# Modulation vectors of a two-block network: column sums by blockwise exchange and one narrow product

### What is the reference?

```python
def modulation(cond, w, b, n):
    m = jax.nn.silu(cond) @ w[:, :n * D_MODEL] + b[:n * D_MODEL]
    return jnp.split(m, n, axis=-1)

for i in range(DEPTH):
    sh, sc, gt = modulation(c_lat, w_ada[i], b_ada[i], 3)
    u = x * (1.0 + sc) + sh
    ...                               # mixer, residual, layer norm
```

### What was edited?

The eight transpositions of a half unit go. VectorE exchanges rows and columns of `macc` in blocks of 32 x 32 (`mod_turn`, L730 of the changed kernel), then reduces along 32 (`mod_part`, L735), which leaves `part` [128, 32]: for each band of 32 partitions the sums over that band. One product with `every32` ([128, 128], four identities of 32 side by side and one above the other) adds the four bands (L2236, 32 columns wide). VectorE takes the result from one bank in four small copies (L745, [32, 8] each) and adds the bias as before. `every32` is made once at the start by VectorE. A half unit now takes one use of the `TP` banks and not two, so the tables of uses are shorter, and the places at which the half units are finished move.

```diff
-    t += [("k", l, 0), ("qa", l, 0)] + [("m", l, 0, w, j) for w in range(2) for j in range(2)]
-    t += [("qa", l, c) for c in range(1, 4)] + [("lat", l, i) for i in range(3)]
+    t += [("k", l, 0), ("qa", l, 0), ("m", l, 0, 0), ("qa", l, 1), ("qa", l, 2), ("m", l, 0, 1), ("qa", l, 3)]
+    t += [("lat", l, i) for i in range(3)]
...
+        def mod_turn(dve, l, i, w):
+
+            dve.wait_ge(mod_sum, mod_done(l, i + 1))
+            nc.vector.transpose(macc[:, w, :], macc[:, w, :]).then_inc(once("sums_turned"), 1)
+
+        def mod_part(dve, n, w):
+
+            dve.wait_ge(once("sums_turned"), n)
+            nc.vector.tensor_reduce(part[:, n % 2, :], macc[:, w, :].rearrange("p (n j) -> p n j", j=32), AX.X, ALU.add)\
+                .then_inc(once("part_ready"), 1)
+
+        def mod_columns(dve, n, w, m, which, layer, c, scale):
...
-            for j, m in enumerate(turns):
-                dve.wait_ge(tp_ready, m)
-                nc.vector.tensor_reduce(msum[:, 4 * j:4 * j + 4], TP[(m - 1) % 2].rearrange("p a (c n) -> p (a c) n", n=P),
-                                        AX.X, ALU.add).then_inc(bank_free(m), 1)
+            dve.wait_ge(tp_ready, m)
+            for a in range(4):
+                rows = slice(32 * a, 32 * a + 32)
+                ins = nc.vector.tensor_copy(msum[rows, :], TP[(m - 1) % 2][rows, 0, a:32:4])
+            ins.then_inc(bank_free(m), 1)
+            turned(dve, m)
             mod_columns_from(msum, which, layer, c, scale)
...
+                mod_turn(dve, l, 0, 0)
                 lo()
-                mod_unit(0, 0)
+                mod_part(dve, 4 * l + 1, 0)
...
+                mod_turn(dve, l, 0, 1)
                 lo()
-                mod_unit(0, 1)
+                mod_part(dve, 4 * l + 2, 1)
                 lo()
+                mod_unit(0, 0)
                 copy_turned(("qa", l, 1), qaT[:, 2:4, :], AD ** -0.5)
                 copy_turned(("qa", l, 2), qaT[:, 4:6, :], AD ** -0.5)
                 mod()
                 lo()
+                mod_unit(0, 1)
...
+            def turn_sums(n, m):
+
+                pe.wait_ge(once("every32"), 4)
+                pe.wait_ge(once("part_ready"), n)
+                turned(pe, m - 2)
+                nc.tensor.matmul(TP[(m - 1) % 2][:, 0, 0:32], every32[:].rearrange("p a i -> p (a i)"), part[:, n % 2, :], start=True,
+                                 stop=True).then_inc(tp_ready, 1)
...
                 step(GA + 2)
+                step(GA + 3)
                 turn_unit(0, 0)
-                step(GA + 3)
-                turn_unit(0, 1)
                 step(GA + 4)
                 turn_qa(1)
                 turn_qa(2)
                 step(GA + 5)
+                turn_unit(0, 1)
...
-                if m == 11:
-                    turn_sums(0, 5, 1, [u.take()[1], u.take()[1]])
+                if m == 13:
+                    turn_sums(10, u.take()[1])
```

More of the change, by code:

```diff
@@ L163, in build @@
         ones_r = sb("ones_r", [P, P], F32R)
+        every32 = sb("every32", [P, 4, 32])
+        part = sb("part", [P, 2, 32])
         L = [ps(f"L{b}", [P, TT, COLS]) for b in range(2)]
@@ L1101, in _ @@
             z_uses = []
-            u.n += 6
+            u.n += 3
             def decay_abs(hd):
@@ L1411, in mod_unit @@
                 def mod_unit(i, w):
-                    mod_columns(dve, 2 * l + i, w, [TURN["m", l, i, w, j] for j in range(2)], 1 - w, 0, 8 * l + KT * i, i == 1)
+                    mod_columns(dve, 2 * l + i, w, TURN["m", l, i, w], 1 - w, 0, 8 * l + KT * i, i == 1)
                 def rope_k():
@@ L1506, in attention_layer @@
                         lo()
+                    dve.wait_ge(ident_loaded, 16)
+                    nc.vector.tensor_reduce(every32[:, 0, :], ident[:].rearrange("p (a i) -> p i a", a=4), AX.X, ALU.add)\
+                        .then_inc(once("every32"), 1)
+                    dve.wait_ge(once("every32"), 1)
+                    for a in range(1, 4):
+                        nc.vector.tensor_copy(every32[:, a, :], every32[:, 0, :]).then_inc(once("every32"), 1)
                     dve.wait_ge(silu_c, 1)
@@ L1601, in attention_layer @@
                         turn_x(l + 1, (8, 12, 16, 17).index(n))
+                    if n in (6, 10):
+                        mod_turn(dve, l, 1, (n - 6) // 4)
+                    if n in (7, 11):
+                        mod_part(dve, 4 * l + 3 + (n - 7) // 4, (n - 7) // 4)
                     if n in (10, 14):
@@ L1678, in _ @@
                 mod_ctx(n - 4)
+                if n == 31:
+                    mod_turn(dve, 0, 4, 0)
+                if n == 35:
+                    mod_part(dve, 9, 0)
             for n in range(SLOTS):
@@ L1684, in _ @@
                 if n == 2:
-                    mod_columns(dve, 4, 0, [u.take()[1], u.take()[1]], 2, 1, KT, True)
+                    mod_columns(dve, 4, 0, u.take()[1], 2, 1, KT, True)
                 mod_next(24 + n)
@@ L1694, in _ @@
                     mod_next(32 + k // 2)
+                if k == 1:
+                    mod_turn(dve, 0, 5, 1)
+                if k == 3:
+                    mod_part(dve, 10, 1)
             lo()
             mod_next(34)
-            mod_columns(dve, 5, 0, [u.take()[1], u.take()[1]], 2, 1, KT + 8, True)
             lo()
             mod_next(35)
+            mod_columns(dve, 5, 0, u.take()[1], 2, 1, KT + 8, True)
             KD, E = ar(12288, TT, 1024), ar(14336, 512)
@@ L1740, in beside_q @@
                 if n == 2:
-                    mod_columns(dve, 6, 0, [u.take()[1], u.take()[1]], 2, 1, 0, False)
+                    mod_columns(dve, 6, 0, u.take()[1], 2, 1, 0, False)
                 if n == 6:
@@ L2192, in _ @@
             pe.wait_ge(ident_loaded, 16)
-            def turn_sums(l, i, w, turns):
-                pe.wait_ge(mod_sum, mod_done(l, i + 1))
-                for j, m in enumerate(turns):
-                    turned(pe, m - 2)
-                    for c in range(4):
-                        a = 512 * j + P * c
-                        last = nc.tensor.transpose(TP[(m - 1) % 2][:, c // 2, P * (c % 2):P * (c % 2) + P], macc[:, w, a:a + P], ident[:])
-                    last.then_inc(tp_ready, 1)
+            def turn_sums(n, m):
[4 more added lines that the diff above has]
+                                 stop=True).then_inc(tp_ready, 1)
             def odd_columns():
@@ L2361, in turn_unit @@
                 def turn_unit(i, w):
-                    turn_sums(l, i, w, [TURN["m", l, i, w, j] for j in range(2)])
+                    turn_sums(4 * l + 2 * i + w + 1, TURN["m", l, i, w])
                 step(GA + 2)
+                step(GA + 3)
                 turn_unit(0, 0)
-                step(GA + 3)
-                turn_unit(0, 1)
                 step(GA + 4)
@@ L2561, in _ @@
                 if n == 2:
-                    turn_sums(0, 6, 0, [u.take()[1], u.take()[1]])
+                    turn_sums(11, u.take()[1])
                 if n == 4:
```

11 lines of the change are left out of this document (5 added, 6 removed).

### Where does the old version spend its time?

One profiled execution on the slowest core, in us unless ns is written; L12 is line 12 of the kernel. 1 busy time (PEld: TensorE's weight loads), 2 busy tenths in 40 slices (PEclk: granted clock), 3 DMA queues, 4 the chain that ended last, 5 costly groups with the idle time before them and its releaser, 6 DMA issues.

```text
span 1670.2 us, 23384 instructions
## 1 busy us (share of the span) xinstructions
PE 1643.7 (98%) x8638; PEld 1400.1 (84%) x8638; DVE 1343.9 (80%) x1772; ACT 899.7 (54%) x1348; POOL 157.4 (9%) x221
## 2 busy tenths in 40 slices
PE   9999999999999999999999999999999999999996
PEld 8888888888888888887877878888877879999985
DVE  6998778979987878787985788888876988867766
ACT  6447564445466654565853466666534374445532
POOL 1100000001100000011211110010101101110000
PEclk9999999999999999999999999999999999999998
DMA  9975555658855545789987964345859869887663
GB/s 328 323 251 176 176 166 164 207 193 292 289 172 173 187 145 182 270 284 331 358 282 235 295 226 136 130 138 182 317 185 341 311 217 293 275 269 261 240 203 111
DMA packets 113160, 388.86 MB, mean 233 GB/s; under 512 B 18252, under 2 KB 19164, under 8 KB 111676
## 3 DMA queue, kind: packets, MB, share of 16 engines
q1 hardware_dynamic: 74944, 268.99, 45.9%
q0 software_dynamic: 27824, 101.18, 19.8%
q10 hardware_dynamic: 10286, 17.25, 3.0%
HBM read 383.19 MB, written 4.19 MB: 232 GB/s over the span
## 4 chain that ended last, share of the span: by engine, by line
PE 93%; DVE 3%; DMA 2%; ACT 1%; issue 1%; DVEq 0%; ACTq 0%; SPq 0%
PE L L396 22%; PE L L397 22%; PE L L403 22%; PE L L442 4%; PE L L438 4%; PE L L436 4%; PE TP L534 3%; PE AB L2601 2%; PE AB L2301 1%; DMA stage<-in_w_stream 1%; PE TP L2314 1%; PE AB L2535 1%; PE AB L2617 1%; PE AB L2304 1%; PE AB L2327 1%
## 5 line engine op out<-in xcount | busy, mean ns | idle before, releaser
L317 ACT ACTIVATE wh<-stage 128x1024 fp32r<-128x1024 f32 x504 | 530.4, 1057 | 463.8 <-PE L L403 221.9
L338 DVE TENSOR_TENSOR wl<-stage,wh 128x1024 fp32r<-128x1024 f32 x504 | 612.8, 1221 | 203.3 <-ACT wh L317 201.8
L396 PE MATMUL L<-wh,xth 128*128 128x512 f32 (+1 forms) x1692 | 680.9, 402 | 1.9 <-DVE xtl L2026 1.3
L397 PE MATMUL L<-wh,xtl 128*128 128x512 f32 (+1 forms) x1692 | 659.0, 389 | 0.0
L403 PE MATMUL L<-wl,xth 128*128 128x512 f32 (+1 forms) x1692 | 454.0, 389 | 0.0
L396 PEld LDWEIGHTS L<-wh,xth 128*128 128x128 f32 x1692 | 318.2, 188 | 67.1 <-issue 3.2
L403 PEld LDWEIGHTS L<-wl,xth 128*128 128x128 f32 x1692 | 317.5, 188 | 66.4 <-DVE wl L338 1.0
L397 PEld LDWEIGHTS L<-wh,xtl 128*128 128x128 f32 x1692 | 318.5, 188 | 62.7 <-issue 2.4
L714 DVE SCALAR_TENSOR_TENSOR macc<-mstage,scols,macc 128x1024 f32<-128x1024 f32 x240 | 306.8, 1278 | 4.3 <-DMA mstage<-in_w_mod 3.8
L781 POOL DMA_DIRECT2D mstage<-in_w_mod x192 | 138.9, 724 | 1240.7 <-DVE macc L714 1044.5
L436 PE MATMUL L<-xth,wh 128*128 128x256 f32 x512 | 125.8, 284 | 0.0
(11 more groups left out here) (275 smaller groups left out, 1464.5 us busy)
## 6 DMA issues: line engine op xcount, KB each, us to landing
stage<-in_w_stream SPq DMA_DIRECT2D x504, 512.0 KB, 4.6
mstage<-in_w_mod POOLq DMA_DIRECT2D x192, 512.0 KB, 6.2
arena<-in_ctx ACTq DMA_DIRECT2D x1, 2048.0 KB, 9.2
x_kept<-X ACTq DMA_DIRECT2D x4, 512.0 KB, 10.3
X<-x_kept ACTq DMA_DIRECT2D x1, 2048.0 KB, 8.3
arena<-in_b_ada ACTq DMA_DIRECT2D x2, 1024.0 KB, 9.1
arena<-in_ln_g ACTq DMA_DIRECT2D x2, 1024.0 KB, 8.8
X<-in_x SPq DMA_DIRECT2D x3, 512.0 KB, 8.1
```

The costliest lines, as they stand in the source:

```text
L317: nc.scalar.activation(wh[:, s % SPLITS].rearrange("p a b -> p (a b)"), stage[:, s % RING, :], ACT.Copy).then_inc(hi_ready, 1)
L338: nc.vector.tensor_tensor(wl[:, s % SPLITS].rearrange("p a b -> p (a b)"), stage[:, s % RING, :], wh[:, s % SPLITS].rearrange("p a b -> p ...
L396: nc.tensor.matmul(dst[:, t, 0:width], xh, w, start=start and k == 0, stop=False, skip_group_check=True)
L397: nc.tensor.matmul(dst[:, t, 0:width], xl, w, start=False, stop=False, skip_group_check=True)
```

### How long did it take before?

| | us |
|---|---|
| median of 3 runs | 1675.24 (1671.69 to 1677.46) |
| the profiled execution | 1672.03 |
| its span on the core | 1670.2 |

### Faster or slower?

About level: a run takes 0.33% more time than it did.

The changed kernel takes 1678.32 us (median of 13 runs, 1675.68 to 1680.51) against 1673.65 us for the kernel before (13 runs beside them): ratio 1.0033, 95% interval 1.0022 to 1.0043. Timed in a second comparison it was 1.0027 (1.0017 to 1.0036). It is about 5 us slower, where no change was forecast: the time lies inside the stated range of 1670 to 1682 us, but the interval of the ratio leaves no change out. Its profiled execution takes 1676.17 us with a span of 1674.4.

A forecast was written before the change was run, and what follows sets the result against it. TensorE's queue was taken to bound the kernel: 8.5 us saved on transpositions against 8.6 us of new waits gave 1672.1 us profiled, 1675 us as median, no change (chance 0.68), range 1670 to 1682 us.

The forecast's parts named there:

- wait 4: At unit 5, TensorE's product behind kv_step(13) waits 3.0 us for VectorE's sum, with two slots of the stream behind it.
- the product, 0.14 us: One 32-column product replaces eight transpositions per half unit; taken as 0.14 us from L2208's row, bounds 0.11 and 0.27.
- What bounds the kernel: TensorE's queue: nearly every microsecond removed from it, or newly waited by it, is one of the kernel.
- Eight transpositions are 0.91 us: A half unit's eight transpositions overlap and cost TensorE 0.91 us; less the product, 0.77 saved, 8.5 us over 11.
- the rival of 272 ns each: Each of 88 transpositions is worth its recorded 272 ns, giving about 1661 us; chance 0.02.
- The exchange 1.22 and the sum 1.23 us: VectorE's added 128x1024 passes per half unit; to the next start, 1.13 us for the exchange and 1.15 for the sum.
- The four copies: VectorE's four small copies and the addition behind them: 0.45 us until the bank is free, bounds 0.3 to 0.8.
- The rival of 2.27 us per exchange: VectorE's exchange takes two steps per element, so each of five waits grows by 1.14 us: 1681 us; chance 0.13.
- the one in which VectorE's work is paid everywhere: VectorE's added 1.45 us is paid in full at all 11 half units, 16 us: 1683 us; chance 0.04.
- Waits 1 to 3: TensorE waits in both layers: half unit (0, 0) 1.0 and 0.6 us, the bank 1.8 each, half unit (0, 1) 0.2 each.
- The sum: Whole kernel: TensorE waits of 8.6 us against 8.5 saved, so the profiled execution goes from 1672.03 to 1672.1 us.
- The level: The median of before stands 3.2 us above its profiled execution, so the changed kernel was put at 1675 us.

The follow-up runs named there:

- Both edits: Changed kernel with unit 5's product behind kv_step(15) instead of kv_step(13) and the layers' half units moved: 1666.00 us, ratio 0.9963 to the kernel before; again 1668.68, 0.9972.

### Why was the prediction wrong, point by point?

**The step that failed** is the price of wait 4, and with it the premise that a microsecond for which TensorE newly waits is one microsecond of the kernel. Unit 5's wait was put in the sum at 3.0 us. It measured 2.94, but TensorE's clock fell behind it, which the sum had no term for, and that added 1.8 us in the trace and some 2.3 in the average timed run. Second to it a term of the sum was mis-sized: the product, 0.14 us, measured 0.27.

- **What bounds the kernel: right.** TensorE's queue is what counts: the time saved or waited there came out at the end in nearly its full size. Both edits together brought 5.4 us under the kernel before, from a saving of 11 times 0.64 us (7.0).
- **Eight transpositions are 0.91 us: right, and the rival of 272 ns each is out.** What they saved in the queue at the layers' ends was 0.60 us per half unit, about the 0.91 less the 0.27 that the product costs.
- **The product, 0.14 us: mis-sized.** The step took the row of L2208 as sixteen products of 0.12 each. It is 0.27 (2.99 less 2.72), at the upper bound that the prediction gave from the earlier trace rows. It is executed in two passes, whose starts lie 0.03 us apart, or 0.10 behind a wait. Eleven times 0.13 is 1.4 us of the miss. The row that was read the earlier trace rows held the answer: the code of L2208 makes eight products (one for each j of range(8)), and the profile counts 16. They are two passes each, so 1.8 us is 0.23 for one product and not 0.12.
- **The exchange 1.22 and the sum 1.23 us: right** (1.24, 1.21). The four copies took 0.68 us where 0.45 was taken for them, inside the stated bounds of 0.3 to 0.8. The rival of 2.27 us per exchange is out. So is the one in which VectorE's work is paid everywhere, by the version with both edits.
- **Waits 1 to 3: right in place, small in size.** Per layer 0.55, 1.54 or 1.55, and 0.38 us, 4.95 in all, where 5.6 was forecast:

```profile
107.21 1.07 PE L405 MATMUL L<-wl,xth 128*128 128x512 f32 x4
108.83 0.38 PE L2236 MATMUL TP<-part,every 128*128 128x32 f32 x2 [0.55 <-issue]
110.98 1.08 PE L405 MATMUL L<-wl,xth 128*128 128x512 f32 x4
114.03 0.66 PE L536 MATMUL TP<-ident,arena 128*128 128x128 f32 x4 [1.54 <-DVE st L745]
116.38 1.08 PE L405 MATMUL L<-wl,xth 128*128 128x512 f32 x4
118.45 0.66 PE L536 MATMUL TP<-ident,arena 128*128 128x128 f32 x4 [0.38 <-DVE st L745]
```

  Still these two stretches took 3.5 us more than before and not 2.6. With 4.95 us of waits and 4 half units at 0.64 saved it would be 2.4; the other 1.1 us lie around the waits. From 110.98 to 116.38 it is 5.40 us, where the kernel before took 3.64 for the same work without the wait (111.80 to 115.44): 1.76 more for a wait of 1.54. Eight transpositions, 1.03 us in one go, are here parted by the wait into two groups of 0.60 and 0.66 us, so they lose part of their overlap.
- **Wait 4, unit 5: the wait right, its price wrong.** In the trace the place cost 5.0 us from product to product: 2.94 waiting, 0.27 for the product that now stands there, and 1.8 for the stretch at the low clock behind it. Putting the product two slots later gave back 5.0 us in the trace and 6 to 7 in the timed runs. The 1.8 us are the largest single part of the miss.
- **Nothing at 699 to 793 and at 976: not the change's.** Of the 1.7 us gained in the first, 1.4 are the wait ahead of 790 us, 3.55 us in the first trace of the kernel before and 2.18 here; the second trace of the kernel before, without that wait, puts it down to the execution. The 1.6 us at 976 are a low clock behind a wait that both kernels have. It came in 7 of 14 traces, among them one of the kernel before. It explains a difference between two single traces. That it comes more often in the changed kernel (3 of its 3 traces, 1 of 2 of the kernel before) is not shown by so few.
- **The sum.** Forecast +0.1 us. Add 1.4 for the product, 1.8 for the clock behind unit 5 (2.3 by the timed runs), and 0.5 for the layers (1.1 around their waits, less the 0.65 by which the waits were shorter): 3.8 to 4.3, against 4.7 measured in both comparisons by the medians. The remainder is within the intervals (each about 1.7 us wide on a side).
- **The level.** The median was put 3.2 us above the profiled execution of the kernel before, from three runs. With 13 and more it was 1671.1 to 1673.7, so 1675 for no change was itself 1.5 to 4 us too high. The range, 1670 to 1682, holds the measured 1678.3, in part by luck. The bounds given for the forecast's own case reached 1679 us by way of the product, which did stand at its upper bound, and of the copies, which mattered little; the low clock, the largest part of the miss, was in none of them.

### What carries over to other kernels?

Work that is moved from a full TensorE to a half idle engine is worth its time only if it is ordered ahead of the point where TensorE asks for it: the same instructions cost 5 us in one order and gained 5 us in another. Price a new TensorE wait of 2 us and more above its length, since a stretch at the lower clock may follow it (here about 1.8 us more when it did), and look at the granted clock in the stretch behind each long wait before two traces are compared. Size a short product by the distance between its wide neighbours with and without it, and see whether it is executed once or twice.

### What did the runs show that was not expected?

- TensorE's granted clock fell to its lower level (0.50 to 0.57 in the stretches shown) behind waits of 2.18 to 3.37 us, wide products then taking 0.63 us and starting 0.43 apart, for 3 to 4 us at a time, and once, in the changed kernel with the product in one pass, for 7. Up to the kernel's end no wait under 2 us was followed by it. The same wait of 2.27 us in the same program had it in one execution and not in the next.
- It also fell once with no wait ahead of it, behind the eight products of one column (here too 16 passes). In the other thirteen traces the same products had no low clock behind them. PE in the third trace with both edits (that of the repeated comparison), in time order, and the stretch by its clock:

```profile
1341.90 1.84 PE L2244 MATMUL AB<-ones,macc 128*128 128x1 f32 x16
1343.60 0.49 PE L398 MATMUL L<-wh,xth 128*128 128x512 f32 x1
...
1344.40 0.63 PE L399 MATMUL L<-wh,xtl 128*128 128x512 f32 x1
```

```profile
1344.00:1348.00 4.00, 4.00 (x12) 3.08 (x11) 3.34 (x12) 1.26 (x2) 0.00 (x0) 0.57 0.59 234
```

- A product of two f32 operands with 32 columns is executed as two passes and costs 0.27 us between wide products; in fp32r it is one, 0.15 us. A transposition in f32 is executed once (88 for 88 in the earlier trace rows).
- Where a wait falls between two turned tiles, their eight transpositions take 0.60 + 0.66 us instead of 1.03.
